# Experts' gate and up products by seven block products, with the down phases moved between them

## What was changed

For all gate and up phases but those of the first expert's first half, the first two groups of 32 rows (64 tokens) are computed by seven block products instead of eight: the weights of a phase are seen as a 2 by 2 grid of blocks of 512 by 704, the tokens' columns as a 2 by 2 grid of 512 by 32. VectorE makes four sums of weight blocks (T1 and T3 into buffers of their own, T2 and T4 in place, in the weight buffer) and four small sums of token blocks. The third row group is still computed in full. A matmul now has 176 moving columns instead of 352. The pieces of a buffer are given back to the DMA queue in the last of the products. Partial sums are copied out of PSUM by ScalarE and added by VectorE, and the hidden product waits for these. The down phases no longer follow their own expert half directly: each stands behind the gate and up phases of a later half, and the last one at the end. The layout of the gate and up weights in memory is permuted to match. Other edits (places of small tensors, the final gain loaded later, all copies of `ye` on ScalarE) follow from this. The core of the diff:

```diff
+FW = FH // 2
+FV = FW // 4
...
-    hp = sbt("hp", [P, 3, FQ])
+    up_rows = sbt("up_rows", [P, 3, FQ])
     sg2 = sbt("sg2", [P, 3, FQ])
     pick = sbt("pick", [P, 3, CAP])
+    token_sum = [sbt(f"token_sum{i}", [P, KC // 2, 32], at=at_) for i, at_ in
+                 enumerate((starts["cst"] + 4 * COL["ones"][0], *(starts["pick"] + 512 * i for i in range(3))))]
...
+    T1 = sbt("T1", [P, KC // 2, FW], at=starts["xT"])
+    T3 = sbt("T3", [P, KC // 2, FW], at=starts["cst"] + 4 * COL["slots"][1])
...
+    HALVES = [(e, half) for e in range(NE) for half in range(2)]
+    ORDER = []
+    for e, half in HALVES:
+        ORDER += [("gate", e, half), ("up", e, half)]
+        if half:
+            ORDER.append(("down", e, 0))
+        elif e:
+            ORDER.append(("down", e - 1, 1))
+    ORDER.append(("down", LAST, 1))
+    turn_of = {phase: i for i, phase in enumerate(ORDER)}
+    part_of = lambda phase: (2, 0, 1)[turn_of[phase] % 3]
...
+    PLAIN = ((0, 0),)
...
-            for n in range(0, 6 * KC * NE, 2):
-                if n == KC:
-                    sp.wait_ge(om_mm, KC + 2)
-                    sp.wait_ge(out_done, 16 * (OUT_1 + 1))
-                if n == KC + 4:
-                    sp.wait_ge(om_mm, KC + 4)
-                if n == 0:
+            for i, phase in enumerate(ORDER):
+                if i == 0:
                     sp.wait_ge(down_mm, blk * (2 * NE) + DOWN_N)
-                elif n >= 3 * KC:
-                    if n == 3 * KC:
-                        sp.wait_ge(blocks_ok, 1)
-                        sp.reg_load(n_blocks, blocks[0:1, 0:1])
-                    done, first, per, value = piece_free(n + 1 - 3 * KC)
-                    sp.wait_ge(done, blk * per + (first + value))
-                pair_load(n)
+                if i == 3:
+                    sp.wait_ge(blocks_ok, 1)
+                    sp.reg_load(n_blocks, blocks[0:1, 0:1])
+                for j in range(KC // 2):
+                    if i == 1 and j == 0:
+                        sp.wait_ge(om_mm, KC + 2)
+                        sp.wait_ge(out_done, 16 * (OUT_1 + 1))
+                    if i == 1 and j == 2:
+                        sp.wait_ge(om_mm, KC + 4)
+                    if i >= 3 and j < KC // 2 - 1:
+                        sp.wait_ge(piece_use, blk * USES_B + (DOWN_USES + 3 * (i - 3) + j + 1))
+                    elif i >= 3:
+                        sp.wait_ge(*end_of(blk, ORDER[i - 3]))
+                    pair_load(phase, j)
...
+        def four_columns(bank, at, lhs, w, start):
+            for c in range(4):
+                last = mm(bk[bank][32 * c:32 * c + 32, at:at + FV], lhs, w[:, FV * c:FV * c + FV], start=start, stop=True,
+                          skip_group_check=True)
+            return last
...
+        def seven_products(blk, phase):
+            kind, e, half = phase
+            bank_x, bank_r, bank_g = (first_bank(kind) + i for i in range(3))
+            w = four_blocks(phase)
+            js = range(KC // 2)
+            third = slice(64, CAP)
+            for j in js:
+                pe.wait_ge(*piece_at(blk, phase, j))
+                start = j == 0
+                four_columns(bank_x, 0, xe[:, j, 0:32], w[:, j, 0, 0], start)
+                four_columns(bank_r, 0, xe[:, 4 + j, 0:32], w[:, j, 1, 0], start)
+                four_columns(bank_g, 0, xe[:, j, third], w[:, j, 0, 0], start)
+                four_columns(bank_g, 0, xe[:, 4 + j, third], w[:, j, 1, 0], False).then_inc(gu_mm, 1)
+            for j in js:
+                four_columns(bank_g, FV, xe[:, j, third], w[:, j, 0, 1], False)
+                last = four_columns(bank_g, FV, xe[:, 4 + j, third], w[:, j, 1, 1], False)
+            last.then_inc(gu_mm, 1)
+            pe.wait_ge(xe_ok, blk * (5 * NE) + (5 * e + 5))
+            for j in js:
+                if j % 2 == 0:
+                    pe.wait_ge(T_ok, T_at(blk, phase, f"T1_{j // 2}"))
+                last = four_columns(bank_r, FV, token_sum[0][:, j], T1[:, j], False)
+            last.then_inc(gu_mm, 1)
+            pe.wait_ge(silu_ok, act_done(blk, phase, "P1"))
+            for j in js:
+                pe.wait_ge(T_ok, T_at(blk, phase, f"T2_{j}"))
+                last = four_columns(bank_x, 0, token_sum[1][:, j], w[:, j, 0, 0], False)
+            last.then_inc(gu_mm, 1)
+            pe.wait_ge(silu_ok, act_done(blk, phase, "P5"))
+            for j in js:
+                last = four_columns(bank_r, FV, token_sum[3][:, j], w[:, j, 1, 1], False)
+            last.then_inc(gu_mm, 1)
+            pe.wait_ge(silu_ok, act_done(blk, phase, "U2"))
+            for j in js:
+                if j % 2 == 0:
+                    pe.wait_ge(T_ok, T_at(blk, phase, f"T3_{j // 2}"))
+                last = four_columns(bank_x, 0, token_sum[2][:, j], T3[:, j], False)
+            last.then_inc(gu_mm, 1)
+            for j in js:
+                pe.wait_ge(T_ok, T_at(blk, phase, f"T4_{j}"))
+                last = four_columns(bank_x, FV, xe[:, 4 + j, 32:64], w[:, j, 1, 0], False)
+                if j < KC // 2 - 1:
+                    last.then_inc(piece_use, 1)
+            last.then_inc(gu_mm, 1)
...
+            rows_end = (2, 5, 8)
...
         def expert(blk, e):
+            gate_up(blk, e, 0)
             if e:
+                narrow(blk, ("down", e - 1, 1))
+            gate_up(blk, e, 1)
+            if e:
+                pe.wait_ge(ye_ok, blk * (LAST + 2) + e)
             else:
                 pe.wait_ge(row_ok, blk * 3 + (SEL_OK + 1))
+            narrow(blk, ("down", e, 0))
...
+                act.wait_ge(hid_ok, hidden_before(blk, e, half))
+                held("A3", first, 0, 0)
+                act.wait_ge(gu_mm, gu_done(blk, phase, "B"))
+                nc.scalar.activation(out[:, 2], bk[first + 2][:, 0:FQ],
+                                     ACT.Silu if kind == "gate" else ACT.Copy).then_inc(silu_ok, 1)
+                held("P5", first + 1, FV, 3 * FV)
+                held("P6", first, 0, FV)
+                held("P4", first, FV, 2 * FV)
+                if kind == "gate":
+                    act.wait_ge(joined_ok, joined(blk, phase, "bottom"))
+                    nc.scalar.activation(out[:, 0:2], out[:, 0:2], ACT.Silu).then_inc(silu_ok, 1)
...
+        def token_sums(blk, e):
+            one, two = slice(0, 32), slice(32, 64)
+            dve.wait_ge(xe_ok, blk * (5 * NE) + (5 * e + 2))
+            V.tensor_tensor(token_sum[0][:], xe[:, 0:4, two], xe[:, 4:8, two], ALU.add)
+            V.tensor_tensor(token_sum[2][:], xe[:, 0:4, one], xe[:, 0:4, two], ALU.subtract).then_inc(xe_ok, 1)
+            dve.wait_ge(xe_ok, blk * (5 * NE) + (5 * e + 3))
+            V.tensor_tensor(token_sum[1][:], token_sum[0][:], xe[:, 0:4, one], ALU.subtract).then_inc(xe_ok, 1)
+            dve.wait_ge(xe_ok, blk * (5 * NE) + (5 * e + 4))
+            V.tensor_tensor(token_sum[3][:], xe[:, 4:8, one], token_sum[1][:], ALU.subtract).then_inc(xe_ok, 1)
...
+        def outer_sums(blk, phase, name):
+            w = four_blocks(phase)
+            a = 0 if name == "T1" else 1
+            for i in range(2):
+                two = slice(2 * i, 2 * i + 2)
+                for j in (2 * i, 2 * i + 1):
+                    dve.wait_ge(*piece_at(blk, phase, j))
+                if name == "T1":
+                    V.tensor_tensor(T1[:, two], w[:, two, 0, 1], w[:, two, 0, 0], ALU.subtract).then_inc(T_ok, 1)
+                else:
+                    V.tensor_tensor(T3[:, two], w[:, two, 1, 1], w[:, two, 0, 1], ALU.subtract).then_inc(T_ok, 1)
+        def inner_sums(blk, phase):
+            w = four_blocks(phase)
+            def second(j):
+                dve.wait_ge(gu_mm, gu_done(blk, phase, f"A{j}"))
+                dve.wait_ge(T_ok, T_at(blk, phase, f"T3_{j // 2}"))
+                V.tensor_tensor(w[:, j, 0, 0], T3[:, j], w[:, j, 0, 0], ALU.add).then_inc(T_ok, 1)
+            def fourth(j):
+                dve.wait_ge(T_ok, T_at(blk, phase, f"T2_{j}"))
+                V.tensor_tensor(w[:, j, 1, 0], w[:, j, 1, 0], w[:, j, 0, 0], ALU.subtract).then_inc(T_ok, 1)
+            second(0)
+            second(1)
+            fourth(0)
+            second(2)
+            fourth(1)
+            second(3)
+            fourth(2)
+            fourth(3)
+        def top(blk, phase):
+            kind, e, half = phase
+            out = (sg2 if kind == "gate" else up_rows)[:, 0]
+            dve.wait_ge(silu_ok, act_done(blk, phase, "U2"))
+            dve.wait_ge(gu_mm, gu_done(blk, phase, "P3"))
+            V.tensor_tensor(out, out, bk[first_bank(kind) + 1][:, 0:2 * FV], ALU.add).then_inc(joined_ok, 1)
+        def bottom(blk, phase):
+            kind, e, half = phase
+            out = (sg2 if kind == "gate" else up_rows)[:, 1].rearrange("p (n w) -> p n w", n=2)
+            dve.wait_ge(silu_ok, act_done(blk, phase, "P4"))
+            V.tensor_tensor(out, out, bk[first_bank(kind)][:, 0:FV].unsqueeze(1).broadcast_to([P, 2, FV]),
```

(206 more changed lines are left out.)

119 lines of the change are left out of this document (50 added, 69 removed).

## The computation

```python
def swiglu(x, w_gate, w_up, w_down):
    return (jax.nn.silu(x @ w_gate) * (x @ w_up)) @ w_down

def moe_swiglu(x, w_router, w_gate, w_up, w_down):
    ...
    for e in range(N_EXPERTS):
        out = out + combine[..., e:e + 1] * swiglu(x, w_gate[e], w_up[e], w_down[e])
    return out
```

## Baseline

| | us |
|---|---|
| time, median of 3 executions | 1414.65 (1413.78 to 1416.44) |
| span of the profiled execution | 1409.1 |
| TensorE busy, whole span | 1358.8 (96%) |
| VectorE busy, whole span | 613.5 (44%) |
| DMA traffic, whole span | 377.61 MB, 268 GB/s |

### Profiler output for the unedited kernel

The page is one execution under the profiler, slowest core; times in us unless marked ns, Lnnn a source line. Parts: engine busy times, 40 slices in busy tenths (PEclk is TensorE's granted clock), DMA queues, the critical chain, the costliest instruction groups (busy, mean ns, idle before and its releaser), DMA issues.

```text
span 1409.1 us, 39392 instructions
## 1 busy us (share of the span) xinstructions
PE 1358.8 (96%) x17916; PEld 983.9 (70%) x17916; DVE 613.5 (44%) x1245; ACT 242.1 (17%) x566; POOL 225.8 (16%) x276
## 2 busy tenths in 40 slices
PE   7899999999999999888999999999999999999997
PEld 5667899999997778776545656566565665656563
DVE  3599378777639377746243112120131202212143
ACT  3144121111015212414200000101000010000102
POOL 5147003221000524162020000000000000000010
PEclk9999999999999999999999999999999999999999
DMA  9553054433453400117979999999999999999981
GB/s 378 185 191 120 1 201 161 156 145 120 165 180 92 126 25 3 63 37 295 366 275 394 405 422 409 422 422 409 423 400 423 404 418 422 402 423 414 420 352 51
DMA packets 58369, 377.61 MB, mean 268 GB/s; under 512 B 8896, under 2 KB 9888, under 8 KB 33371
## 3 DMA queue, kind: packets, MB, share of 16 engines
q1 hardware_dynamic: 50064, 353.75, 63.0%
q0 software_dynamic: 4832, 17.17, 3.3%
q10 hardware_dynamic: 3306, 4.17, 0.8%
HBM read 367.15 MB, written 7.91 MB: 266 GB/s over the span
## 4 chain that ended last, share of the span: by engine, by line
PE 89%; DVE 6%; ACT 3%; issue 1%; DMA 0%; SPq 0%; DVEq 0%
PE bk L1812 32%; PE bk L1829 16%; PE bk L842 10%; PE bk L1099 10%; PE bk L1724 2%; PE bk L1047 2%; PE bk L1384 1%; DVE left L2456 1%; DVE tops L2454 1%; PE bk L1305 1%; PE bk L1266 1%; PE bk L1258 1%; PE bk L1250 1%; PE bk L1240 1%; PE bk L1232 1%
## 5 line engine op out<-in xcount | busy, mean ns | idle before, releaser
L1812 PE MATMUL bk<-part,xe 128*32 128x352 f32 x6144 | 459.1, 459 | 1.7 <-DVE xe L3008 1.7
L1812 PEld LDWEIGHTS bk<-part,xe 128*32 128x32 f32 x6144 | 260.5, 110 | 195.3 <-issue 136.6
L1829 PE MATMUL bk<-part,hidT 128*32 128x256 f32 x4224 | 232.6, 379 | 0.0
L1829 PEld LDWEIGHTS bk<-part,hidT 128*32 128x32 f32 x4224 | 152.1, 110 | 77.7 <-issue 1.3
L3077 DVE TENSOR_TENSOR hp<-sg,bk 128x352 f32<-128x352 f32 x48 | 37.2, 774 | 364.3 <-PE bk L1812 364.3
L842 PE MATMUL bk<-xg,ring 128*128 128x288 f32 x336 | 87.1, 417 | 10.0 <-DMA ring<-in_weights 8.4
L842 PE MATMUL bk<-mx,ring 128*128 128x288 f32 x384 | 96.2, 409 | 0.0
L842 PEld LDWEIGHTS bk<-mx,ring 128*128 128x128 f32 x384 | 72.0, 190 | 20.4 <-issue 0.8
L3103 DVE COPY ye<-bk 32x256 f32<-32x256 f32 x48 | 20.3, 422 | 150.9 <-PE bk L1829 150.2
L842 PEld LDWEIGHTS bk<-xg,ring 128*128 128x128 f32 x336 | 64.3, 194 | 29.0 <-issue 9.0
L3356 POOL TENSOR_TENSOR free_rows<-row_ss 128x1 f32 x7 | 5.4, 770 | 472.0 <-DVE xe L3018 447.1
(11 more groups left out here) (604 smaller groups left out, 1642.1 us busy)
## 6 DMA issues: line engine op xcount, KB each, us to landing
part<-in_experts SPq DMA_DIRECT2D x192, 1408.0 KB, 16.8
ring<-in_weights SPq DMA_DIRECT2D x121, 512.0 KB, 5.8
ro<-in_weights SPq DMA_DIRECT2D x8, 512.0 KB, 9.1
expert_rows<-ye ACTq DMA_DIRECT2D x7, 384.0 KB, 8.6
Ss<-in_states SPq DMA_DIRECT2D x1, 2048.0 KB, 7.5
out_wkv_sample<-Ss SPq DMA_DIRECT2D x8, 256.0 KB, 2.8
cst<-in_consts SPq DMA_DIRECT2D x1, 1341.0 KB
xT<-in_xT SPq DMA_DIRECT2D x2, 576.0 KB, 4.1
```

The lines of the kernel that those rows point to most:

```text
L1812: last = mm(banks[g][32 * c:32 * c + 32, 0:FQ], xe[:, k, 32 * g:32 * g + 32], parts[PART_OF[ph]][:, FH * k + FQ * c:FH * k + FQ * c + FQ], ...
L1829: last = mm(down_bk[g // 2][32 * q:32 * q + 32, 256 * (g % 2):256 * (g % 2) + 256], hidT[:, half, g, 32 * m:32 * m + 32], parts[PART_OF[ph ...
```

## Forecast, written ahead of the run

TensorE and the DMA engines were taken to be at their limit together. 9 us of idle queue, less 5 us to the end, plus 1 to 2 us of tail gave +5 us: 1420 us, range 1402 to 1434.

## Timing with the edit

Change in run time: +5.0%.

The changed kernel takes 1485.16 us (median of four, 1482.33 to 1489.82) against 1415.55 us for the kernel before beside it: 1.0505 times as long, 95% interval 1.0468 to 1.0542. That is 70 us slower; 5 us slower was forecast.

The account below looks back on a forecast made before the run.

Parts of the forecast that it names:

- Each of 30 phases becomes about 13.15 us, 36 us less in all.: TensorE's gate and up phases: seven products do 11/12 of the columns, from 14.35 us each to about 13.15.
- The DMA queue is backlogged: Weight transfers: about five pieces always outstanding, no byte removed, so most of TensorE's 36 us turns into waits for weights.
- VectorE's sums of about 14 us a phase, with 2 us lost at seven experts' borders: Block sums hidden only while weights come early; some 16 us behind an expert's last product against a 14.45 us down phase.
- Buffers come free only at a phase's end, about 9 us of idle queue in the first expert: First expert: queue fills all three buffers, idles about 9 us until the first such phase ends, never made up.
- 5 us less from the last landing to the end: Kernel's end: a slightly shorter way from the last landing to the end, taking 5 us off.
- The distance from the last load's issue to the last matmul's end stays: Kernel's end: the last load was issued some 43 us before the matmuls' end, and that distance stays.
- A tail longer by 1 to 2 us: Kernel's end: a longer tail adds 1 to 2 us to the sum.
- The other side, 1399 us if the queue could move more: Queue moves more than 416 GB/s, TensorE sets the pace, some 16 of 36 us remain: 1399 us; faster given 0.28.

Follow-up runs that it names:

- the split kernel: The kernel before with every gate and up matmul of 352 columns issued as two of 176 with the same weights, no sums: 1500.7 us.

## Review

### Why the prediction was wrong

The main cause of the 70 us: TensorE's program came too slowly. The change cuts the columns of a gate or up phase by a twelfth but raises its matmuls, each with a weight load, from 192 to 352. Each is an instruction of 64 bytes, and the program reaches TensorE in blocks of 16,384 bytes, 128 pairs, through the same DMA engines as the expert weights. In the changed kernel a block came every 6.4 us (median from 800 to 1350 us of the span), while 128 pairs of 176 columns last 4.8 us. That leaves 55 gaps of TensorE, 72.4 us in all, where the kernel before had none; 51 of the 54 gaps over 0.3 us end 1.2 to 1.6 us after such a block has landed. The kernel before, with only its matmuls cut in two, took 1500.7 us instead of 1411.3, with 128 pairs between gaps. The changed kernel took 1445.6 us with 64 pairs a phase fewer for the same columns, and an unchanged 1486.1 us with VectorE's sums taken away. With a quarter of the weights' bytes moved, the split kernel took 1413.9 us and the changed one 1379.3 us. So it takes both, more instructions and loaded DMA engines: more instructions with light transfers cost 3 us (1413.9 us against 1410.5 for the kernel before, run beside it), and loaded DMA engines cost the kernel before no gap at all.

The Trainium skill, "Runtime: NRT & Kernel Launch", section "Instruction fetch mechanics", says that the program is refilled in 16 KiB blocks of 256 instructions over a DMA queue of the sequencer's own, while the current block runs. The trace agrees, with 2.31 MB in 141 packets before and 2.95 MB in 180 after. It also calls the cost of crossing a block "mostly hidden". Here that holds for the kernel before, whose blocks last 6.9 us and more, and fails for blocks of 4.8 us while the weights fill the engines.

An account of the difference, from the two profiled executions. Their spans are 1409.1 and 1484.5 us, 75.4 us apart. The experts' first matmul starts 3.2 us later (710.4 and 713.6 us), their matmuls take 69.1 us more (684.5 and 753.6 us from the first to the end of the last), and what follows them takes 3.1 us more. The 69.1 us are made up of:

- 32 us less for fewer columns: 30 phases at 13.13 us instead of 14.18;
- 72.4 us of gaps;
- about 19 us for running empty and filling again around the gaps, an estimate: two phases, from 1027.9 to 1060.3 us, take 32.4 us with 4.8 us of gaps, against 26.25 us without any, so 0.3 us more for each gap, times 55;
- 2.6 us of waits for the next expert's rows;
- about 5 us of TensorE at the lower of its two clock levels (1.2 instead of 2.4 GHz), right behind three of the gaps: the granted clock is 0.83 from 810 to 820, from 870 to 880 and from 1340 to 1350 us.

That gives 67 us; 2 us stay without a place.

Point by point:

- "Each of 30 phases becomes about 13.15 us, 36 us less in all." This is the step that failed: it put the supply of TensorE's program at nothing. As TensorE's own pace it was nearly right: 26.25 us for two phases with light transfers. (The gain in pace is 32 us, not 36: before, four phases take 56.7 us from the first matmul to the first of the next phase, 14.18 each; the 14.35 of the busy time includes the overlap of matmuls of neighbouring phases.) In the changed kernel a phase took 16.7 us on average (six experts in 571 us, less two down phases of 14.25 each, over four). The step counted columns and left out how the instructions get there.
- "The DMA queue is backlogged", so most of the 36 us turns into waits for weights. The backlog was real (share 1.01 before), but what reached TensorE late was its program, not the weights. In the changed kernel the share is 0.91 to 0.94 and a piece lands in 12.8 us instead of 16.8, since TensorE asks more slowly. VectorE did wait for weights, 68.5 us in 18 waits, but of this only the 2.6 us of late rows reached TensorE.
- VectorE's sums of about 14 us a phase, with 2 us lost at seven experts' borders. The durations were right (0.89 us for 704 elements, 1.62 for 1408), and in the changed kernel they cost nothing that shows (1486.1 us without them). With the gaps mostly gone the mechanism appears: in the changed kernel with fewer pairs TensorE waited 21.8 us for the next expert's rows, seven times 2.1 to 3.9 us where 14 us in all were forecast, and ran at its lower clock behind each of these waits. Leaving the sums out there saved 21 us.
- Buffers come free only at a phase's end, about 9 us of idle queue in the first expert. This term was too large. From 745 to 765 us, around the end of the first changed phase, the DMA share is 0.78 where it was 1.01 before, which is about 5 us of idle engines; in the changed kernel with 64 pairs a phase fewer and without VectorE's sums it is 0.85, about 3 us.
- 5 us less from the last landing to the end. Nothing was given for this term, and it went the other way: from the last landing of weights to the end it was 31.7 us before, 46.4 in the changed kernel and 41.8 with fewer pairs and no sums. In this last kernel the weights had all landed at 1381.1 us, 3.7 us later than before (1377.4), and 10 of the 14 us by which it is slower than the kernel before come after that. It took 1424.7 us with the DMA engines full, near the 1420 us forecast, but with 30 us of gaps among it and not by the forecast terms, so the nearness is luck.
- The distance from the last load's issue to the last matmul's end stays. It did: 42.9 us before, 44.3 after.
- A tail longer by 1 to 2 us. From the last up phase's end to the end of the span it grew by 2.6 us, 43.8 to 46.4; VectorE turns rows until 1468.7 us, 1.5 us past the last matmul, before it copies `ye`.
- The other side, 1399 us if the queue could move more. Whether it can was not shown. With a quarter of the bytes asked of it, the changed kernel reached 1379.3 us, 32 us under the kernel before: that is what the change would be worth if the DMA engines had room.

### What to carry to other kernels

Before cutting matmuls into smaller ones, count instructions as well as columns: 128 pairs of weight load and matmul are one block of program, and while a kernel fills the DMA engines such a block should last longer than the 6 to 7 us that passed here from one block to the next. Gaps put down to "issue" that come after equal numbers of instructions point to the program's supply; halving the columns of each matmul in the old kernel tests that in one run. When fewer flops meet full DMA engines, first ask what else travels through them.

### What the runs showed of the hardware

A block of TensorE's program arrived every 6.1 to 6.4 us (medians) with the DMA engines at a share of 0.91 to 0.97 (the changed kernel and the split one), and made TensorE wait 0.4 us at most at a share of 0.38 to 0.40, where a block was used up in 4.8 us. The packet itself takes about 1 us under either load. In the stretch looked at closely, TensorE resumed 1.6 us after the packet that started at 1053.4 us had ended, and that packet had started 3.8 us after TensorE resumed from the gap before it. That fits a request for the next block made when one is entered, and a wait behind the weights before the packet starts; how far ahead the requests are made was not measured. Weight loads of 32 columns kept up with matmuls of 176 columns at 37 ns a pair (704 in 26.25 us), four column groups side by side. In the changed kernel with fewer pairs each of TensorE's seven waits of 2.1 to 3.9 us was followed, within 1.2 us of the first matmul behind it, by a stretch at the lower clock level: behind the wait that ended at 1057.7 us the granted clock was 0.50, and 16 matmuls of 352 columns took 2.35 us instead of 1.18.
